# ScalarE's order in a one-layer diffusion backbone: the first gate group ahead of tile 1's eviction, tile 11's weight split ahead of tile 9's eviction

**Profile.** The page is one execution under the profiler, slowest core; times in us unless marked ns, Lnnn a source line. Parts: engine busy times, 40 slices in busy tenths (PEclk is TensorE's granted clock), DMA queues, the critical chain, the costliest instruction groups (busy, mean ns, idle before and its releaser), DMA issues.

```text
span 1106.8 us, 13875 instructions
## 1 busy us (share of the span) xinstructions
PE 1042.0 (94%) x4890; PEld 838.0 (76%) x4890; DVE 913.3 (83%) x877; ACT 640.2 (58%) x582; POOL 251.2 (23%) x212
## 2 busy tenths in 40 slices
PE   4899998989998999989999999999999999999966
PEld 2677675768886888877888888888888888888842
DVE  2765899989988446768999999999999999999937
ACT  5757887811103111336777776767777777767714
POOL 0130332232312000021623132222323131323210
PEclk9999999999999999989999999999999999999988
DMA  9820202225636433469999999999999999999449
GB/s 328 282 63 1 76 1 76 76 80 167 195 130 247 191 115 114 183 267 420 423 381 381 385 373 380 384 385 374 385 380 383 382 377 388 383 383 390 177 174 396
DMA packets 73868, 295.38 MB, mean 267 GB/s; under 512 B 12678, under 2 KB 47590, under 8 KB 61543
## 3 DMA queue, kind: packets, MB, share of 16 engines
q1 hardware_dynamic: 64024, 277.54, 66.5%
q0 software_dynamic: 9504, 16.80, 4.0%
q10 hardware_dynamic: 304, 0.57, 0.1%
HBM read 283.33 MB, written 29.36 MB: 283 GB/s over the span
## 4 chain that ended last, share of the span: by engine, by line
PE 75%; DMA 7%; DVE 7%; ACT 5%; issue 2%; SPq 2%; POOL 1%; POOLq 0%; DVEq 0%; ACTq 0%
PE main L758 11%; PE main L760 11%; PE main L759 11%; PE lat L758 11%; PE lat L760 11%; PE lat L759 11%; PE main L1047 3%; PE lat L885 1%; DMA ada_buf<-in_ada_w 1%; PE b L1077 1%; DMA fin_y<-y_d 1%; DVE rows L1733 1%; DMA x_all<-in_ctx 1%; PE b L930 1%; ACT L1243 1%
## 5 line engine op out<-in xcount | busy, mean ns | idle before, releaser
L1788 DVE TENSOR_TENSOR w_lo<-raw,w_hi 128x2048 fp32r<-128x2048 f32 x192 | 428.7, 2286 | 20.3 <-ACT w_hi L1345 20.3
L1345 ACT ACTIVATE w_hi<-raw 128x2048 fp32r<-128x2048 f32 x192 | 353.5, 1910 | 4.7 <-PE lat L760 4.5
L758 PE MATMUL lat<-w_hi,xT_hi 128*128 128x512 f32 x512 | 206.5, 403 | 2.6 <-DVE xT_lo L2025 2.6
L760 PE MATMUL lat<-w_hi,xT_lo 128*128 128x512 f32 x512 | 200.6, 392 | 0.0
L759 PE MATMUL lat<-w_lo,xT_hi 128*128 128x512 f32 x512 | 200.3, 391 | 0.0
L691 POOL DMA_INDIRECT y_d<-y_e,id_now x32 | 67.6, 2112 | 351.0 <-DVE y_e L2040 349.3
L758 PE MATMUL main<-h_hi,ws_hi 128*128 128x512 f32 x320 | 128.8, 403 | 5.2 <-POOL ws_lo L634 4.3
L760 PE MATMUL main<-h_hi,ws_lo 128*128 128x512 f32 x320 | 125.2, 391 | 0.0
L759 PE MATMUL main<-h_lo,ws_hi 128*128 128x512 f32 x320 | 125.1, 391 | 0.0
L758 PEld LDWEIGHTS lat<-w_hi,xT_hi 128*128 128x128 f32 x512 | 96.9, 189 | 29.4 <-DVE w_lo L1788 7.6
L760 PEld LDWEIGHTS lat<-w_hi,xT_lo 128*128 128x128 f32 x512 | 96.5, 189 | 21.1
(11 more groups left out here) (309 smaller groups left out, 1633.7 us busy)
## 6 DMA issues: line engine op xcount, KB each, us to landing
raw<-in_exp_w_gate SPq DMA_DIRECT2D x32, 2048.0 KB, 12.0
raw<-in_exp_w_up SPq DMA_DIRECT2D x32, 2048.0 KB, 14.1
raw<-in_exp_w_down SPq DMA_DIRECT2D x32, 2048.0 KB, 13.8
piece<-in_ada_w SPq DMA_DIRECT2D x16, 1024.0 KB, 5.3
piece<-in_w_in SPq DMA_DIRECT2D x10, 1024.0 KB, 7.6
ada_buf<-in_ada_w SPq DMA_DIRECT2D x8, 1024.0 KB, 13.0
fin_y<-y_d SPq DMA_DIRECT2D x8, 1024.0 KB, 12.1
x_all<-in_x SPq DMA_DIRECT2D x2, 2048.0 KB, 11.4
```

Of the source, the lines that this page charges most:

```text
L758: pe.matmul(out_ap, a[0], b[0], start=first, stop=False)
L760: return pe.matmul(out_ap, a[1], b[0], start=False, stop=last)
L1345: act.activation(w_hi[k][:], raw[c.slot][:, UNIT * hf:UNIT * hf + UNIT], ACT.Copy).then_inc(S["hi_done"], 1)
L1788: dve.tensor_tensor(w_lo[k][:], raw[c.slot][:, UNIT * hf:UNIT * hf + UNIT], w_hi[k][:], ALU.subtract)\
```

**Timings so far.**

| what | value |
|---|---|
| time, median of 3 runs | 1108.88 us (1107.47 to 1108.92) |
| the profiled execution's own time | 1108.53 us |
| span of the profiled execution | 1106.8 us |
| TensorE matmul busy | 1042.0 us, 94% |
| VectorE busy | 913.3 us, 83% |
| ScalarE busy | 640.2 us, 58% |
| GpSimd busy | 251.2 us, 23% |
| share of TensorE in the chain that ended last | 75% |

**Reference program.**

```python
h = rmsnorm(x, norm1_g) * (1 + sc1) + sh1                  # adaLN; the context has its own sc, sh
xr, gr, v, bgt, cgt = split(h @ w_in)                      # 5 x 512 columns
xc = shift_conv(xr, rnn_conv_w) + rnn_conv_b
for each of two directions:                                # RG-LRU
    r = sigmoid(xc @ wa + ba);  i = sigmoid(xc @ wx + bx)  # 8 heads of 64
    log_a = -8 * r * softplus(-lam)
    h_dir = linear_scan(exp(log_a), sqrt(-expm1(2 * log_a)) * i * xc)
y_rnn  = gelu(gr) * (h_forward + h_backward)
y_conv = bgt * grid_short_conv(cgt * v)
x = x + g1 * (concat(y_rnn, y_conv) @ w_out)
m = rmsnorm(x, norm2_g) * (1 + sc2) + sh2
x = x + g2 * hier_moe(m)                                   # top 2 of 8 experts in the best of 4 groups
return rmsnorm(x, final_norm_g)
```

**Patch.** Two moves in ScalarE's list. `si0 sr0 te0` stand ahead of `post1 split3`, and `split11` stands ahead of `post9`. The other engines' lists are as they were, and GpSimd's order of `low` and `y_low` does not change either.

```diff
 ACT_ORDER = order("""
-    post0 split2 post1 split3 si0 sr0 te0 si1 root0 sr1 te1 post2 split4 root1 sr2 te2 si2 post3 split5 root2 yhi0 si3
+    post0 split2 si0 sr0 te0 post1 split3 si1 root0 sr1 te1 post2 split4 root1 sr2 te2 si2 post3 split5 root2 yhi0 si3
     sr3 te3 post4 split6 root3 sr4 te4 si4 post5 split7 root4 yhi1 si5 sr5 te5 post6 split8 root5 sr6 te6 si6 post7 split9
-    root6 yhi2 si7 sr7 te7 post8 split10 root7 post9 split11 yhi3 split12 split13 yhi4 split14 yhi5 split15 post14
+    root6 yhi2 si7 sr7 te7 post8 split10 root7 split11 post9 yhi3 split12 split13 yhi4 split14 yhi5 split15 post14
     split16 post15 split17 split18 split19 yhi6 wo0 wo1 wo2 yhi7 wo3""")
```

**Outcome.** New time over old: 0.9955, so close to no change.

The changed kernel takes 1104.71 us (median of 11 runs, 1100.9 to 1108.7), the kernel before beside it 1108.92 us (11 runs, 1106.16 to 1113.87). The medians lie 4.2 us apart. The ratio over all these runs is 0.9955, 95% interval 0.9938 to 0.9973: faster by 0.45%, or 5.0 us (3.0 to 6.9). The profiled execution has a span of 1102.9 us against 1106.8.

What follows compares the result with a forecast made beforehand. The prediction took everything behind the moves as a chain, with the experts bound by TensorE. Gains of 1.5 + 1.3 to 2.6, about 3.2 us, gave 1105.7 us from 1108.9, range 1103.2 to 1108.0.

Steps and rivals of the forecast that it cites:

- the first move: Gate group 0: sigmoid table load waits only for the first gate product, at 78.41 instead of 79.92; gain 1.5 us.
- The sigmoids of group 1: Projection gates: sigmoids of group 1 and root 0 come 0.7 us later, taken by VectorE's slack ahead of the next convolution.
- The later split of tile 3: ScalarE in the projection: eviction and split move some 10 us later, to about 88.5 to 90.7; tile 3 starts only about 100.
- The second move: Tile 11's wait ends 3.3 us earlier, about 2.0 us handed back; 1.3 us left, up to 2.6 if the scan is spared.
- the 3.3 us that were in reach: Tile 11: eviction of tile 9 ends the wait at about 234.1, 3.3 us earlier, before what VectorE hands back.
- Behind it all is a chain: Everything behind, to the kernel's end: a chain with the experts bound by TensorE, so the sum of about 3.2 us holds.
- The way to no gain: Blocked scan, GpSimd's collisions with VectorE and later weight-transfer waits leave 1108.5 us; within 0.2% 0.30, slower 0.04.
- The second term: Gain at tile 11 from its earlier split: 1.3 us, up to 2.6 if the scan is spared.

**Why the prediction was right on the time and wrong on the first move.**

The main cause of the gain: the second half of the first gate group can start only when ScalarE's sigmoids have freed its PSUM banks, and with these sigmoids ahead of tile 1's eviction and tile 3's split, TensorE no longer stands still for 2.27 us there, nor runs at a lower clock behind the stand. Alone, this move made the kernel faster by 0.37% (ratio 0.9963, 0.9943 to 0.9983), both moves by 0.45%; and it moved the next tile of the input projection, tile 2, from 10.46 to 6.27 us after the first gate product.

- **The first move was given 1.5 us; it is worth 4.2.** This step failed, by its size. The prediction let the table load of these sigmoids wait for the first gate product, took the time by which the eviction and the split had delayed that load, and stopped there. In the run the load did not wait, and the clock came on top. Three parts add up to 4.19 us. In a kernel with this move, but with ScalarE made to wait for the first gate product ahead of the load, the second half of the group started 3.23 instead of 4.58 us after the first product: 1.35 us, which is the part that was forecast. Letting the load run ahead, while ScalarE had nothing else to do, was 1.15 us more (tile 2 at 6.27 instead of 7.42). The clock is the rest, 1.69 us: with the load held back tile 2 came 3.04 us earlier than before, and 1.35 of that is the wait.
- **The clock behind the stand was left out.** The rows of the kernel before already showed it: the second half of the group took 2.49 us where the first took 1.88. When the old order was kept and TensorE given products of constants to do in the wait, the same gates ran in 1.96 and 1.88 us, and tile 2 came 1.68 us earlier although no wait had become shorter. That measures the clock's part by itself, and it agrees with the 1.69 us.
- **The sigmoids of group 1 were to come 0.7 us later, and VectorE's slack to take it.** Wrong in sign: they start 12.65 us after the first gate product instead of 13.82, 1.17 us earlier, since the load that runs ahead and the gates' clock had not been counted. Nothing had to be taken up. The later split of tile 3 cost nothing, as forecast: TensorE shows no wait ahead of that tile.
- **The second move (tile 11's split ahead of tile 9's eviction) was given 1.3 us, up to 2.6 if a scan of VectorE is spared.** About right at tile 11's start: with both moves it starts 155.21 us after the first gate product, with the first alone 156.37, 1.16 us apart. The low part of the weights is no longer what ends tile 11's wait, and GpSimd's step that writes it fell on the backward scan as forecast: 2.77 us instead of 0.69, which puts off the last output product and with it tile 9's eviction by 2.1 us (the product starts at 152.72 against 150.60 us), and so eats most of the 3.3 us that were in reach. The Trainium skill, "GPSIMD Engine Reference", section "Specifications", names contention with VectorE instructions that read two SBUF inputs; the scan reads two, and the rows agree. In time the second move alone was not clear of no change (0.9989, 0.997 to 1.0008); its middle is 1.2 us.
- **Behind it all is a chain, so the sum holds to the end.** Right in the main: the output products of the second and third channel tile came 4.20 and 4.18 us earlier, tile 11 4.71 us, VectorE's step on it 4.50 us, the first expert's input 4.36 us, and the measured time fell by 5.0 us (3.0 to 6.9). The two moves' 4.2 and 1.2 us are more than the 4.71 at tile 11. The difference lies in a gate group between them: after a stand of 4.4 to 4.5 us TensorE needed 4.43 us to the second half of that group in the trace of after, and 3.76 in that of before. The way to no gain that the prediction had named, later waits taking up what the blocked scan left, did not come about.
- **The time of 1105.7 us was near the measured 1104.7, but in part by luck.** The second term was about right, and the first too small by 2.7 us; 3.2 us lies inside the measured 3.0 to 6.9 only at its low end, and the runs of one kernel alone spread over nearly 8 us. A single pair of traces agrees less well than the parts above, as the clock falls or stays after the same stand. Ahead of the first gate of expert 1, TensorE stood 2.37 us in both traces, but then had eight products at 0.63 to 0.66 us before and none after the change. That is about 1.6 us of the two spans' difference (eight products 0.43 instead of 0.23 us apart). It goes with neither move: slow products followed this stand also with the first move alone and with the second alone, but not with the old order and TensorE kept busy in the first group's wait.

**What to carry to other kernels.**

Where TensorE stands between two short pieces of work, look at the durations of the very next products, not only at the wait. Here they took 2.49 us where their equals took 1.88, so the wait was paid a second time, and removing it gave back both. When ScalarE's steps are put in another order, ask of each table load what now stands ahead of it: here one that could run while the engine had nothing to do was worth 1.15 us. A step of GpSimd moved to an idle time of its own is not free while VectorE is on the path; count what it will block, here 2.1 us.

**What was not expected of the hardware.**

- A table load ran 9.6 us ahead of the product that its sigmoid waited for; with one more wait on the same product written ahead of the sigmoid, it ran 1.10 us after that product's start, and tile 2 came 1.15 us later. So in these kernels what waits are written, not only their order, decides on which side of a wait the load lies. Why the load is placed so stays open.
- A stand of 2.27 us between gates was followed by a lower TensorE clock in both traces that had it, and cost 1.7 us more; one of 0.92 us was not. After a stand of 2.37 us ahead of the second expert's products the clock fell in three of the six traces (before, after and four variants), that of before among them, and stayed in the others, that of after among them: the fall is not certain, and the traces' spans scatter by it.
